# Attention scores of twelve tiles in pairs, by seven block products, with the sums on VectorE

## The edit

The steps 3 to 14 are taken as six pairs (an odd tile and the even one after it). The two score products of a pair are one product of 2 x 2 blocks (256 rows by 1024 times 1024 by 1024), and the change forms it by Strassen's manner in Winograd's order: seven block products of four matmuls (28) in place of 32. Five products are made in the odd step, two in the even one. The four differences of blocks of A (t1 to t4, 128 x 2048 each) are made once on VectorE in step 2; per pair VectorE makes four sums of blocks of the turned inputs (s1, s2, s4 and one in place of b's upper half) and seven sums of products (u2, u3 and the blocks in PSUM), and ScalarE copies the first product to SBUF. The scores now use the four banks of pss and pst. In the paired steps the output product runs one tile later (output(s - 2) in place of residual(s - 1)): step 3 does the output of tile 2, step 4 none, step 5 that of tile 3. Step 15 does two outputs and step 16 one, as the unpaired tiles 15 and 16 need. The residual rows x1r get a third buffer, in columns of W that the expert weights take later, so the loads of the first expert's up and down weights move from steps 2 and 3 to step 15. The orders of work on SyncE, GpSimd, ScalarE and VectorE are rewritten to fit, and a few semaphores move into the first stage.

```diff
+            s1, s2, s4 = [W[:, 4096 + DC * i:4096 + DC * i + DC].rearrange("p (k n) -> p k n", k=4) for i in range(3)]
+            p1, u2, u3 = [W[:, 5632 + DC * i:5632 + DC * i + DC] for i in range(3)]
+            pT_side = W[:, 4096:5120].rearrange("p (c n) -> p c n", c=8)
+            t1, t2, t3, t4 = [W[:, 8192 + 2048 * i:10240 + 2048 * i].rearrange("p (k n) -> p k n", k=4) for i in range(4)]
+            a11, a12, a21, a22 = A[:, 0:4, 0:512], A[:, 0:4, 512:1024], A[:, 4:8, 0:512], A[:, 4:8, 512:1024]
...
+            bank = [pss[:, 0:2, :].rearrange("p h n -> p (h n)"), pss[:, 2:4, :].rearrange("p h n -> p (h n)"),
+                    pst[:, 0:4, :].rearrange("p k n -> p (k n)"), pst[:, 4:8, :].rearrange("p k n -> p (k n)")]
+
+            def paired(i):
+                return 3 <= i <= 14
+
+            def pair_of(i):
+                return (i - 3) // 2
+
+            def scores_of(i):
+                return pst[:].rearrange("p (h k) n -> p h (k n)", h=HEADS) if paired(i) and i % 2 == 0 else pss[:]
...
-                    for s in range(NT + 1):
-                        if s + 3 < NT:
+                    for s in range(NT):
+                        if s <= 3:
                             load_n(s + 3)
-                        if 1 <= s < NT - 1:
+                        if 1 <= s <= 2:
                             split_prob(s)
-                        if s in (2, 3):
-                            load_part(sp, EPL, 0, s - 1, 0)
-                        if s >= 1:
-                            if s + 1 < NT:
+                        if 1 <= s <= 3:
+                            store_x2(s - 1)
+                            load_r(s + 2)
+                            store_h3(s - 1)
+                            split_h3(s - 1)
+                        if paired(s) and s % 2 == 0:
+                            if s > 4:
+                                store_h3(s - 3)
+                                split_h3(s - 3)
+                            split_prob(s - 1)
+                            if s < 14:
+                                load_n(s + 3)
+                                load_n(s + 4)
+                            prob_away(s)
+                            if s > 4:
+                                store_x2(s - 2)
                                 load_r(s + 1)
-                            store_x2(s - 1)
-                            store_h3(s - 1)
-                        if 0 <= s - 1 < NT - 2:
-                            split_h3(s - 1)
+                        if paired(s) and s % 2 and s > 3:
+                            prob_back(s - 1)
+                            if s > 5:
+                                store_h3(s - 3)
+                                split_h3(s - 3)
+                            store_x2(s - 2)
+                            load_r(s + 1)
+                        if s == NT - 2:
+                            prob_back(NT - 3)
+                            sp.wait_ge(S["prod"], 42)
+                            load_part(sp, EPL, 0, 2, 0)
+                            store_h3(NT - 5)
+                            split_h3(NT - 5)
+                            for i in (NT - 4, NT - 3):
+                                if i == NT - 3:
+                                    split_prob(NT - 2)
+                                store_x2(i)
+                                load_r(i + 3)
+                                store_h3(i)
+                                split_h3(i)
+                            load_part(sp, EPL, 0, 1, 0)
                         if s == NT - 1:
-                            sp.wait_ge(S["s_psum"], NT - 1)
+                            store_x2(NT - 2)
+                            store_h3(NT - 2)
...
+                    def keep_p1(j):
+                        act.wait_ge(S["prod"], 7 * j + 1)
+                        need(act, S["blocks"], 7 * j - 5)
+                        act.activation(p1, bank[0], ACT.Copy).then_inc(S["p1_done"], 1)
...
+                        if paired(s) and s % 2:
+                            keep_p1(pair_of(s))
+                            if s > 5:
+                                square2(s - 3)
+                                gate_exps(s - 4)
+                            i = s - 3 if s > 3 else 1
+                            lgT_out(i)
+                            square2(i + 1)
+                            gate_exps(i)
+                            continue
+                        if paired(s):
+                            square1(s - 1)
+                            exps(s - 1)
+                            if s > 4:
+                                lgT_out(s - 3)
+                            square1(s)
+                            exps(s)
+                            if s == 14:
+                                square2(s - 2)
+                                gate_exps(s - 3)
+                            continue
...
                         need(dve, x1n_here[i % 2], 16 * QUADS * ((i - 1) // 2))
-                        need(dve, S["s_psum"], i - 2)
+                        if i < 5:
+                            need(dve, S["s_psum"], i - 2)
+                        else:
+                            dve.wait_ge(S["prod"], 7 * (pair_of(i) - 1) + (3 if i % 2 else 6))
                         turn_split(dve, h2T[i % 2][:], x1n[i % 2][:]).then_inc(S["h2T_done"], 1)
...
+                    def differences():
+
+                        dve.wait_ge(S["o_psum"], 1)
+                        dve.tensor_tensor(t1, a12, a11, ALU.subtract).then_inc(S["sums"], 1)
+                        dve.tensor_tensor(t3, a22, a12, ALU.subtract).then_inc(S["sums"], 1)
+                        dve.wait_ge(S["sums"], 1)
+                        dve.tensor_tensor(t2, a22, t1, ALU.subtract).then_inc(S["sums"], 1)
+                        dve.wait_ge(S["sums"], 3)
+                        dve.tensor_tensor(t4, a21, t2, ALU.subtract).then_inc(S["sums"], 1)
+
+                    def sums(j):
+                        a, b = h2T[1], h2T[0]
+                        dve.wait_ge(S["h2T_done"], 2 * j + 3)
+                        need(dve, S["prod"], 7 * (j - 1) + 5)
+                        dve.tensor_tensor(s1, b[:, 0:4, :], b[:, 4:8, :], ALU.add).then_inc(S["sums"], 1)
+                        dve.wait_ge(S["sums"], 4 + 4 * j + 1)
+                        dve.tensor_tensor(s2, s1, a[:, 0:4, :], ALU.subtract).then_inc(S["sums"], 1)
+                        dve.tensor_tensor(b[:, 0:4, :], a[:, 0:4, :], b[:, 0:4, :], ALU.subtract).then_inc(S["sums"], 1)
+                        dve.wait_ge(S["sums"], 4 + 4 * j + 2)
+                        need(dve, S["prod"], 7 * j)
+                        dve.tensor_tensor(s4, a[:, 4:8, :], s2, ALU.subtract).then_inc(S["sums"], 1)
+
+                    def make_u2(j):
+                        dve.wait_ge(S["prod"], 7 * j + 2)
+                        dve.wait_ge(S["p1_done"], j + 1)
+                        need(dve, S["blocks"], 7 * j)
+                        dve.tensor_tensor(u2, bank[2], p1, ALU.add).then_inc(S["blocks"], 1)
+
+                    def block11(j):
+                        dve.wait_ge(S["prod"], 7 * j + 3)
+                        dve.tensor_tensor(bank[0], bank[0], p1, ALU.add).then_inc(S["blocks"], 1)
+
+                    def make_u3(j):
+                        dve.wait_ge(S["prod"], 7 * j + 4)
+                        dve.wait_ge(S["blocks"], 7 * j + 1)
+                        dve.tensor_tensor(u3, bank[3], u2, ALU.add).then_inc(S["blocks"], 1)
+
+                    def block22(j):
+                        dve.wait_ge(S["prod"], 7 * j + 5)
+                        dve.wait_ge(S["blocks"], 7 * j + 3)
+                        dve.tensor_tensor(bank[3], bank[1], u3, ALU.add).then_inc(S["blocks"], 1)
+                        dve.tensor_tensor(u2, bank[1], u2, ALU.add).then_inc(S["blocks"], 1)
+
+                    def block21(j):
+                        dve.wait_ge(S["prod"], 7 * j + 6)
+                        dve.tensor_tensor(bank[2], bank[2], u3, ALU.add).then_inc(S["blocks"], 1)
+
+                    def block12(j):
+                        dve.wait_ge(S["prod"], 7 * j + 7)
+                        dve.wait_ge(S["blocks"], 7 * j + 5)
+                        dve.tensor_tensor(bank[1], bank[1], u2, ALU.add).then_inc(S["blocks"], 1)
+
+                    def smax(i):
+                        if not paired(i):
+                            dve.wait_ge(S["s_psum"], plain(i))
+                        else:
+                            dve.wait_ge(S["blocks"], 7 * pair_of(i) + 7)
                         need(dve, S["nb_done"], i - 1)
-                        dve.tensor_reduce(mx[:], pss[:], X, ALU.max).then_inc(S["max_done"], 1)
+                        dve.tensor_reduce(mx[:], scores_of(i), X, ALU.max).then_inc(S["max_done"], 1)
...
+                    def close(i):
+                        add_x2(i + 1)
+                        route(i)
+                        make_h3(i + 1)
+
```

(189 more changed lines are left out.)

94 lines of the change are left out of this document (69 added, 25 removed).

## The computation

```python
def memory_attend(h, mem_k, mem_v, w_xq, w_xo):
    B, T, _ = h.shape
    q = (h @ w_xq).reshape(B, T, X_HEADS, X_HEAD_DIM)
    s = jnp.einsum('bqhd,bkhd->bhqk', q, mem_k.astype(q.dtype)).astype(jnp.float32) * (X_HEAD_DIM ** -0.5)
    p = jax.nn.softmax(s, axis=-1).astype(q.dtype)
    o = jnp.einsum('bhqk,bkhd->bqhd', p, mem_v.astype(q.dtype)).reshape(B, T, D_MODEL)
    return o @ w_xo
...
    x = x + memory_attend(rms_norm(x, g_xattn), mem_k, mem_v, w_xq, w_xo)
    x = x + hier_moe(rms_norm(x, g_ffn), w_rg, b_rg, w_re, b_re, w_eg, w_eu, w_ed)
```

## Baseline

| what | value |
|---|---|
| time, median of 3 runs | 2368.36 us (2365.25 to 2373.75) |
| the profiled execution | 2369.39 us, span 2367.8 us |
| TensorE (PE) busy | 2313.7 us, 98% of the span |
| VectorE (DVE) busy | 1236.6 us, 52% |
| ScalarE (ACT) busy | 430.1 us, 18% |
| GpSimd (POOL) busy | 667.3 us, 28% |
| in 1000 to 1344 us, inside the stage | PE 344.00, DVE 183.83, ACT 64.85, POOL 41.14 us busy |
| granted clock of TensorE, same stretch | 1.00 of full speed |

### Profiler output for the unedited kernel

One profiled execution on the slowest core, in us unless ns is written; L12 is line 12 of the kernel. 1 busy time (PEld: TensorE's weight loads), 2 busy tenths in 40 slices (PEclk: granted clock), 3 DMA queues, 4 the chain that ended last, 5 costly groups with the idle time before them and its releaser, 6 DMA issues.

```text
span 2367.8 us, 33847 instructions
## 1 busy us (share of the span) xinstructions
PE 2313.7 (98%) x10585; PEld 1104.2 (47%) x10586; DVE 1236.6 (52%) x3210; ACT 430.1 (18%) x1016; POOL 667.3 (28%) x818
## 2 busy tenths in 40 slices
PE   8999999999999998999999998999999999999997
PEld 4444444444444575444444443444444444444443
DVE  1598787887887412355555554433443344334432
ACT  2222222222211132111111111111111111111111
POOL 1113223222132100011111113444444444444432
PEclk9999999999999999999999999999999999999999
DMA  7422312213233336664444328957597659797993
GB/s 255 165 85 66 120 67 87 100 63 102 86 121 137 146 122 231 192 185 128 126 125 125 116 85 302 354 204 291 202 365 282 231 211 372 276 368 276 357 362 139
DMA packets 160581, 451.47 MB, mean 191 GB/s; under 512 B 33298, under 2 KB 81962, under 8 KB 151898
## 3 DMA queue, kind: packets, MB, share of 16 engines
q1 hardware_dynamic: 127378, 375.54, 44.7%
q0 software_dynamic: 32624, 74.15, 8.8%
q10 hardware_dynamic: 480, 0.55, 0.1%
HBM read 363.95 MB, written 100.58 MB: 196 GB/s over the span
## 4 chain that ended last, share of the span: by engine, by line
PE 56%; issue 1%; DVE 1%; DMA 1%; POOL 0%; POOLq 0%; SPq 0%; ACT 0%; DVEq 0%; ACTq 0%
PE r_pss L2354 17%; PE r_psx L2354 11%; PE r_psx L2306 10%; PE r_pss L2283 8%; PE r_psk L2354 6%; PE r_psr L2320 1%; PE r_psr L2364 1%; PE r_pss L2364 1%; PE r_pss L2355 0%; PE r_pss L2402 0%; DMA table_scratch<-r_val,r_slot 0%; PE r_psx L2355 0%; PE r_psk L2355 0%; PE r_psk L2339 0%; PE r_psk L2338 0%
## 5 line engine op out<-in xcount | busy, mean ns | idle before, releaser
L868 PE MATMUL a_psz<-W 128*128 128x512 f32 x1088 | 480.4, 596 | 3.2 <-ACT W L564 1.8
L2354 PE MATMUL r_pss<-W,r_h2T 128*64 x1312 | 433.1, 488 | 3.8 <-issue 2.7
L2355 PE MATMUL r_pss<-W,r_h2T 128*64 128x256 f32 (+1 forms) x1312 | 433.1, 489 | 0.0
L673 DVE SCALAR_TENSOR_TENSOR yacc<-aext,pcol,yacc 128x256 f32<-128x256 f32 x928 | 376.9, 484 | 0.0
L868 PEld LDWEIGHTS a_psz<-W 128*128 128x128 f32 x1088 | 204.2, 191 | 243.1 <-issue 237.8
L2354 PEld LDWEIGHTS r_pss<-W,r_h2T 128*64 128x64 f32 x1312 | 180.3, 138 | 258.6 <-issue 217.0
L2355 PE MATMUL r_psx<-W,r_x1r 128*64 128x512 f32 x656 | 294.9, 592 | 0.0
L2354 PE MATMUL r_psx<-W,r_x1r 128*64 x656 | 294.9, 592 | 0.0
L2306 PE MATMUL r_psx<-W 128*128 128x512 f32 x544 | 241.9, 598 | 2.5 <-PEq L123 1.4
L2283 PE MATMUL r_pss<-W,r_h2T 128*128 128x512 f32 x480 | 209.6, 595 | 0.0
L523 POOL TENSOR_TENSOR W<-W 128x512 f32<-128x512 f32 x34 | 130.9, 3852 | 267.9 <-ACT W L650 267.9
(11 more groups left out here) (371 smaller groups left out, 2675.4 us busy)
## 6 DMA issues: line engine op xcount, KB each, us to landing
W<-in_w_expert_gate SPq DMA_DIRECT2D x32, 2048.0 KB, 9.7
W<-in_w_expert_up SPq DMA_DIRECT2D x32, 2048.0 KB
W<-in_w_expert_down SPq DMA_DIRECT2D x32, 2048.0 KB, 11.8
W<-in_x_prompt SPq DMA_DIRECT2D x32, 512.0 KB, 4.2
x_scratch<-W SPq DMA_DIRECT2D x18, 512.0 KB, 2.9
r_x1r<-x_scratch SPq DMA_DIRECT2D x17, 512.0 KB, 4.4
x_scratch<-r_x SPq DMA_DIRECT2D x17, 512.0 KB, 5.3
h_scratch<-r_h SPq DMA_DIRECT2D x17, 512.0 KB, 2.6
```

The source lines that it names most:

```text
L673: ins = dve.scalar_tensor_tensor(out=out, in0=src, scalar=w, in1=yacc[:, i, :], op0=ALU.mult, op1=ALU.add)
L868: last = pe.matmul(psz[bank][:], hT[t.par][:, k, :], w_in[bank][:, k, :], start=(k == 0), stop=(k == KD - 1))
L2354: pe.matmul(out[0:HALF, :], xt[:, 0:HALF], W[:, bass.ds(base + at, n)], start=start, stop=stop)
L2355: return pe.matmul(out[HALF:P, :], xt[:, HALF:P], W[:, at:at + n], start=start, stop=stop)
```

## A guess before measuring

The prediction took TensorE as never idle where the change acts; -20.7 us saved, +25 us of waits at the start and +12 us in later even steps gave near +16 us, trimmed for overlap to 2381 us, range 2364 to 2397.

## Measured

Slower: a run takes 0.76% more time than it did.

The kernel became slower, by less than 1%: 2387.45 us, median of 6 runs (2386.17 to 2394.47), against 2371.70 us before (2365.25 to 2373.75, 6 runs). The ratio of the runs is 1.0076, with a 95% interval of 1.0064 to 1.0089; the two medians alone stand 15.75 us, or 0.66%, apart. The profiled execution has a span of 2384.9 us.

What follows compares the result with a forecast made beforehand.

Steps and rivals of the forecast that it cites:

- The saving of 20.7 us: TensorE, six pairs: 28 matmuls in place of 32 save 3.45 us per pair, 20.7 us in all.
- the forecast's two parts: TensorE's step of 29.36 us: 13.81 us of scores and 15.2 us of output and router products.
- 25 us of waits at the start: Steps 2, 3 and 4: TensorE waits on VectorE about 3, 6 and 16 us, together 25 us.
- a second wait of some 3 us: After step 4: the second product's sums wait for two softmaxes; counted within the about 16 us of step 4.
- 2.5 us in each later even step: Five later even steps: turned probabilities and turned h3 come late, 12 us in all.
- The turned probabilities: Each of five later even steps: they come 1.1 us late (6.2 + 2.03 against 7.2).
- The turned h3: Each of five later even steps: it comes about 1.4 us late.
- 8.4 us: VectorE's chain behind an output product: the stored and reloaded h3s comes 8.4 us after add, routing and h3.
- Some us, or nothing, in step 15: Step 15: two weight loads and two outputs crowded there may add some us, or nothing.
- The deduction at the end: Whole sum: a little less than the near +16 us forecast, as the waits overlap in part.
- The durations that the forecast scaled from half the columns: Step 2, VectorE: four differences of A about 2.4 us each, scaled from 1.23 us for half the columns.

Runs made afterwards that it cites:

- the mended order: Changed kernel with sums and turns early and the output product of tile 2 moved from step 3 to step 4: 2361.78 us, ratio 0.9965 to the kernel before.

## Looking back

### Why the prediction was right about the direction, and which of its terms were off

The kernel became slower (2387.45 against 2371.70 us; ratio 1.0076) because TensorE, which limits this stage, waited for VectorE while the new pipeline filled. In the first steps, 2 to 5, this cost 28 us: 21.1 us idle in three waits, 3.0 us more until the sums for the second pair were made, and 3.9 us in products at half clock behind the first two waits. Against that stand 20.7 us saved by the seven block products in all six pairs. With the sums, the turns and one output product put in an order that leaves no wait above 1.2 us in those steps, the same arithmetic took 2361.78 us, 0.35% less than the kernel before (0.9965, interval 0.9951 to 0.9979), with the granted clock at 1.00 throughout those steps.

- **The saving of 20.7 us, an eighth of the scores of twelve tiles: right in the main.** Seven block products take 24.2 us where a pair of tiles took 27.6 us. (Of a step of 29.36 us the forecast's two parts, 13.81 and 15.2 us, leave out some 0.35 us of small router products ahead of the output product, which changes nothing here.)
- **25 us of waits at the start (about 3, 6 and 16 us in steps 2, 3 and 4): right in places and sizes, but without the clock.** Idle time was 3.99, 6.07 and 11.08 us. In the last place, between steps 4 and 5, the forecast had a second wait of some 3 us, for the sums of the second product. It was there: these sums ended at 1069.25 us and the product started at 1069.30, 3.0 us later than it could have behind a first product of full pace. It does not show as idle time, as the first product ran slow and filled it. So 24.1 us of waits stand against the 25. What the sum left out is the clock: at the end of each of the three waits the granted clock was 0.50 to 0.51, and behind the first two, where no other wait covered it, the products cost 1.7 and 2.2 us more. The total came to 28 us.
- **2.5 us in each later even step, 12 us in all: mis-sized, 5.7 us measured (6.4 us with two short waits in odd steps).** The turned probabilities came 0.99 to 1.00 us late, as forecast (1.1; its own terms give 1.03). The turned h3 was to be 1.4 us late in each and was 0.41 and 0.28 us late in two of the five: its store and load landed 6.9 to 7.5 us after it was made. The forecast took 8.4 us from one step of the kernel before, and that step was not typical: of the ten steps from 1093 to 1365 us there, eight took 6.8 to 7.0 us, one 7.4, and the one that it read 8.3.
- **Some us, or nothing, in step 15: it was 4.5 us more than before.** TensorE waited 4.33 us for a residual add (1.49 us of wait before), and the output products behind it ran 1.7 us long. VectorE made that add (at 1352.78 us) behind the turn and the quotient of other tiles, though the output product that it needs had ended at 1349.4. None of the runs altered this.
- **The deduction at the end was wrong.** The terms added up to +16 us, and the forecast took a few us off (2381 us, 13 us above the 2368.36 known then) for waits that might overlap. They stand one behind the other on TensorE, so none took from another: the ratio means some 18 us. That even the undiminished sum comes so near is in part luck: 6 us too much in the even steps made up for most of the 3.9 us of low clock and the 4.5 us of step 15.
- **VectorE's load was not the cause.** The changed kernel keeps it busy for 37.77 of 57.06 us in a settled pair. When the start was put in order, it did 51.50 us of work in 69.69 us, from the first score product of step 2 to the second pair's first block product, where the changed kernel had spread 53.14 us over 94.51.
- The durations that the forecast scaled from half the columns held: a difference of 2048 columns took 2.29 us (forecast 2.4), a sum of 512 columns 0.69 us. The Trainium skill, in "VectorE: DVE Perf Modes", section "The TRN2 errata", states 2291 ns and 691 ns for a float32 tensor_tensor add at these two sizes; the trace agrees.

What stays open: of the 20.7 us the mended order kept only 6 to 8. Its trace shows the waits of the even steps (about 1 to 1.8 us each) and step 15's 4.22 us, with 1.7 us of slower products behind it, still there; with the short waits of step 2 and the odd steps they come to 13 us more than before. Whether another order removes them was not tried.

### What to carry to other kernels

A saving in the limiting engine's steady state must be held against the cost of filling the new pipeline once: list, for each of the first steps, what the limiting engine has to do while the chain of the others runs, and look for a step that lost its covering work (here the step without an output product). Then put what the limiting engine needs next ahead of bookkeeping on the engine that feeds it, above all into stretches where that engine idles anyway (VectorE idled 9.24 us in step 2 and 12.79 us in step 3 here). And a wait of several microseconds on TensorE can cost more than itself: add the products that then run at the lower clock, unless the product behind them waits for something else until later anyway. Last, a duration for a forecast is better read from several steps than from one: the one read here for the stored and reloaded h3s was the longest of the ten steps around it.

### What the runs showed of the hardware

- The price of a wait in clock. Behind idle times of 3.99, 6.07, 11.08 and 4.33 us TensorE's products ran 1.7, 2.2, 2.7 and 1.7 us longer in sum, at a granted clock of 0.50 to 0.61 in the first 2.8 to 4.2 us, and were back at 1.00 afterwards; behind the waits of 1.00 us and less the matmuls kept their pace (7.11 us for the half of an output product). With the sums and the turns put early, a wait of 4.37 us and, one block product later, one of 2.94 us gave two slow products (6.23 and 6.78 us against 3.60), at 0.58 and 0.53. What the slow products cost depended on what came behind: where the next product was held for its sums until 1069.25 us, they cost nothing. The Trainium skill, in "TensorE: Matmul & The Clock Gate", section "What's actually happening", says that the throttled clock is the default and that activity releases it; the trace agrees with a granted clock of 0.50 to 0.51 right after the three longest waits of the start.
- The store to HBM and load back that finishes a transposition took 6.9 to 7.5 us from the end of h3 to the landing in the later even steps and 6.9 us in step 4 (1050.65 to 1057.50). In the kernel before it took 6.8 to 8.3 us in the ten steps from 1093 to 1365 us (8.3 from 1152.10 to 1160.42, 6.9 from 1181.47 to 1188.40): a round trip whose length varies by over a microsecond within one kernel.
